# Two tiles of a gated projection interleaved, and a feed-forward weight load cut into blocks

## The chip, the cores and the metric

The kernel runs on the 8 cores of one Trainium2 chip. Cores exchange nothing: core 2b works on the first half of batch entry b, core 2b+1 on the second half with the sequence reversed. The metric is the device time in microseconds (us) of the slowest core. Engines are called PE (TensorE, matmuls), ACT (ScalarE), DVE (VectorE), POOL (GpSimd) and SP (SyncE); POOL and SP also issue DMAs.

## The reference

One block of a diffusion backbone. `D_MODEL` is 1024, `D_FF` 2816, a sequence has 4096 latent tokens.

```python
u = _modulate(_rms_norm(x, norm1_g[i]), sh1, sc1)
# _mixer: u @ w_in feeds two bidirectional scans, and ends in merge:
y_gla = _head_rms_norm(o, gla_norm_g, u.dtype) * jax.nn.silu(pp[3])
y_m = h * jax.nn.sigmoid(pp[8])
gate_gla, gate_m = jnp.split(jax.nn.sigmoid(pp[10]), 2, axis=-1)
y = gate_gla * (y_gla @ w_br_gla) + gate_m * (y_m @ w_br_mlstm)
mix = y @ w_out
# and around it:
x = x + g1 * mix
x = x + g2 * _swiglu(_modulate(_rms_norm(x, norm2_g[i]), sh2, sc2), w_ffn_in[i], w_ffn_out[i])
return _rms_norm(x, final_g)
```

The change touches the last lines of `merge` with the residual (`tail_a`) and the SwiGLU (`tail_b`).

## The kernel before

The phases follow each other with barriers between them, at which every engine waits for all work so far: modulation vectors, normed input, the scan of gated linear attention (`gla_phase`), normed input in column order, the mLSTM scan (`mlstm_phase`), `tail_a`, `tail_b`. Only the last two change.

Each engine runs its instructions in the order in which the program emits them through `op` and `k.dma`. A tile has a token (`Tok`) that remembers its last writer and its readers. An instruction that reads a tile waits for the last writer, and one that writes it waits for the last writer and for all readers. This holds for DMAs too, on the queue that issues them: `k.dma` lets POOL or SP wait before it issues. Each of the two queues also has 8 semaphores in turn, so that a DMA waits for the eighth before it.

`tail_a` (lines 931 to 1005) first loads four weight matrices on POOL, converting them from f32 to bf16: `wgt` (8 DMAs of 128x2048), `wbg`, `wbm` and `wo` (8 each of 128x1024). `load_w2` (L927) gives all DMAs of a matrix one token. Then come 16 tiles of 128 tokens, each as one straight piece of program:

- SP loads `txs` (x), `ygt` and `ymt`; each has two buffers, used by even and odd tiles.
- `norm_transpose` (L326 to L349): ACT squares (L327) and takes the root (L329), DVE inverts (L331), ACT scales (L332), PE transposes in eight pieces (L338), ACT (L343) and DVE (L347) take turns to write the eight pieces of `uTt`.
- 32 matmuls on `wgt` (L976) and 4 sigmoids (L978).
- Transposes of `ygt` and `ymt` (L961), each copied from PSUM by ACT (L963).
- 16 matmuls on `wbg` (L984), 16 on `wbm` (L991), DVE products with the gates and their sum `ysb` (L995).
- Transpose of `ysb` (L961), copy (L963), 16 matmuls on `wo` (L1000), DVE product (L1002) and residual sum with `txs` (L1004), then a store on POOL to the scratch tensor `x1_scr`.

All tiles but `txs`, `ygt`, `ymt` and `x1t` have one buffer.

`tail_b` (lines 1007 to 1060) loads `wfi` on POOL (8 DMAs of 128x5632 under one token) and then `wfo` (22 DMAs of 128x1024 under one token). It works in four groups of 512 tokens: four norms into `u2T`, 22 steps `fc` of 8+8 matmuls on two column blocks of `wfi` (L1032, L1036) with a silu (L1039) and a product into `hT` (L1040), then 8 x 22 matmuls on `wfo` (L1047) and the output. The first L1047 waits for the last DMA of `wfo`.

Of the kernel before, what the change touches and what calls it, by code (L numbers as in the profile page):

```python
# [170 lines left out]
def build(stage=9):  # L171
# [34 lines left out]
    with ExitStack() as st0:  # L206
# [724 lines left out]
        def tail_a():  # L931
            with ExitStack() as st:
# [7 lines left out]
                small = alloc(st, "tsmall", [128, 2], F32); t_small = Tok()  # L940
                uTt = alloc(st, "uTt", [128, 8, 128], BF16); t_uTt = Tok()
                ygt = [alloc(st, "ygt%d" % i, [128, D], BF16) for i in range(2)]; t_ygt = [Tok(), Tok()]
                ymt = [alloc(st, "ymt%d" % i, [128, D], BF16) for i in range(2)]; t_ymt = [Tok(), Tok()]
                yTg = alloc(st, "yTg", [128, 8, 128], BF16); t_yTg = Tok()
                yTm = alloc(st, "yTm", [128, 8, 128], BF16); t_yTm = Tok()
                gsig = alloc(st, "gsig", [128, 2048], F32); t_gsig = Tok()
                ysg = alloc(st, "ysg", [128, D], F32); t_ysg = Tok()
                tmpm = alloc(st, "tmpm", [128, D], F32); t_tmpm = Tok()
                ysb = alloc(st, "ysb", [128, D], BF16); t_ysb = Tok()
                ysT = alloc(st, "ysT", [128, 8, 128], BF16); t_ysT = Tok()  # L950
                x1t = [alloc(st, "x1t%d" % i, [128, D], F32) for i in range(2)]; t_x1t = [Tok(), Tok()]
# [13 lines left out]
                for i in range(NT_OWN):  # L965
                    b = i % 2
                    k.dma("sp", xs[b][:], x_d[i * 128:(i + 1) * 128, :], writes=[t_xs[b]])
                    k.dma("sp", ygt[b][:], ygla_scr[i * 128:(i + 1) * 128, :], reads=[t_ygla_scr[i]], writes=[t_ygt[b]])
# [4 lines left out]
                    for q in range(4):
                        pb, tpb = tbank()
                        for kc in range(8):
                            op("pe", lambda e: e.matmul(pb[:, :], lhsT=uTt[:, kc, :], rhs=wgt[:, kc, q * 512:(q + 1) * 512], start=(kc == 0), stop=(kc == 7)),  # L976
                               reads=[t_uTt, t_wgt], writes=[tpb], signal=(kc == 7))
                        op("act", lambda e: e.activation(out=gsig[:, q * 512:(q + 1) * 512], in_=pb[:, :], func=AF.Sigmoid), reads=[tpb], writes=[t_gsig])  # L978
                    tr8(ygt[b], t_ygt[b], yTg, t_yTg)
                    tr8(ymt[b], t_ymt[b], yTm, t_yTm)  # L980
                    for half in range(2):
                        pb, tpb = tbank()
                        for kc in range(8):
                            op("pe", lambda e: e.matmul(pb[:, :], lhsT=yTg[:, kc, :], rhs=wbg[:, kc, half * 512:(half + 1) * 512], start=(kc == 0), stop=(kc == 7)),  # L984
                               reads=[t_yTg, t_wbg], writes=[tpb], signal=(kc == 7))
                        op("dve", lambda e: e.tensor_tensor(out=ysg[:, half * 512:(half + 1) * 512], in0=pb[:, :], in1=gsig[:, half * 512:(half + 1) * 512], op=ALU.mult),
                           reads=[tpb, t_gsig], writes=[t_ysg])
                    for half in range(2):
                        pb, tpb = tbank()
                        for kc in range(8):  # L990
                            op("pe", lambda e: e.matmul(pb[:, :], lhsT=yTm[:, kc, :], rhs=wbm[:, kc, half * 512:(half + 1) * 512], start=(kc == 0), stop=(kc == 7)),  # L991
                               reads=[t_yTm, t_wbm], writes=[tpb], signal=(kc == 7))
                        op("dve", lambda e: e.tensor_tensor(out=tmpm[:, half * 512:(half + 1) * 512], in0=pb[:, :], in1=gsig[:, 1024 + half * 512:1536 + half * 512], op=ALU.mult),
                           reads=[tpb, t_gsig], writes=[t_tmpm])
                    op("dve", lambda e: e.tensor_tensor(out=ysb[:], in0=ysg[:], in1=tmpm[:], op=ALU.add), reads=[t_ysg, t_tmpm], writes=[t_ysb])  # L995
                    tr8(ysb, t_ysb, ysT, t_ysT)
# [155 lines left out]
```

How the kernel before makes its waits and increments, by code:

```python
    def _wait(self, e, s, v):  # L63
        if self.waited[e].get(s, 0) >= v:
            return
        self.eng[e].wait_ge(self.semh[s], v)
        self.waited[e][s] = v
        self.nwaits += 1
        self.log[e].append(("wait", s, v))
# [26 lines left out]
    def op(self, e, fn, reads=(), writes=(), signal=True):  # L96
        if e != "pe":
            exr = [t for t in reads if t.ex]
            if exr:
                writes = list(writes) + exr
        self._deps(e, reads, writes)
        ins = fn(self.eng[e])
        self.nops += 1
        if signal:
            self.cnt[e] += 1
            ins.then_inc(self.semh[e], 1)
            ticket = (e, self.cnt[e])
            self.log[e].append(("inc", e, 1, self.nops))
        else:
            assert e == "pe"
            ticket = (e, self.cnt[e] + 1)
        self._record(ticket, reads, writes)
        return ticket
# [1 line left out]
    def dma(self, q, out, in_, reads=(), writes=(), **kw):  # L115
        slots = self.dma_slots[q]
        nm = slots[self.dma_rr[q] % len(slots)]
        self.dma_rr[q] += 1
        if self.cnt[nm] > 0:
            self._wait(q, nm, self.cnt[nm])
        self._deps(q, reads, writes)
        ins = self.eng[q].dma_start(out=out, in_=in_, **kw)
        self.cnt[nm] += 16
        ins.then_inc(self.semh[nm], 16)
        self.log[q].append(("inc", nm, 16, self.nops))
        ticket = (nm, self.cnt[nm])
        self._record(ticket, reads, writes)
        self.nops += 1
        return ticket
```

## Time and profile before

| | us |
|---|---|
| median of 3 runs | 5187.5 |
| the three runs | 5168.21, 5187.5, 5249.2 |
| the profiled execution's own time | 5168.21 |
| its span on the slowest core (core 7) | 5166.6 |
| spans of the 8 cores | 5153.6 to 5166.6 |
| PE busy | 3079.7 (60%) |
| DVE busy | 1557.8 (30%) |
| ACT busy | 1545.3 (30%) |
| PE's share of the chain that ended last | 44% |
| DMA's share of that chain | 12% |

Times in the trace run from the span's start. `tail_a`'s first weight load is issued at 3711, its last instruction at 4430; `tail_b` runs from there to the end. A row of a timeline gives the start, the duration, the engine, the line, what is written and read, and in brackets how long the engine was idle before and what ended the idle time. Rows of POOL and SP named DMA_DIRECT2D are issues, not transfers; the start of one and the start of the next, where the second waits for the first, give the price of a transfer with its wait. The size in KB of a DMA is that of what it writes: a load that converts from f32 to bf16 reads twice that.

### The profile page before, as it was taken

To read this page: it belongs to the slowest core of one execution; us is meant where nothing else is said; L and a number is where in the kernel's file an instruction comes from. 1 tells how busy PE (TensorE), PEld (TensorE's weight loads), DVE (VectorE), ACT (ScalarE), POOL (GpSimd) and SP (SyncE) were. 2 spreads that over 40 slices of the span, in tenths; PEclk is the share of its full clock that TensorE was granted. 3 is DMA by queue.
4 is the path that set the end of the run, shared out by engine and by line. 5 is a ranking of instruction groups with operands and counts; after the bars stand their busy time and mean duration, and the time that the engine had idled before them with its cause. 6 is when DMAs were issued, how large, how long until landed. Compare 5 with 4: busy or idle time off the path is not lost.

```text
span 5166.6 us, 53602 instructions; the slowest of 8 cores (5153.6 to 5166.6 us)
## 1 busy us (share of the span) xinstructions
PE 3079.7 (60%) x17256; PEld 1676.4 (32%) x17256; DVE 1557.8 (30%) x3828; ACT 1545.3 (30%) x2967; POOL 260.1 (5%) x430
## 2 busy tenths in 40 slices
...
DMA packets 62086, 212.75 MB, mean 41 GB/s; under 512 B 8529, under 2 KB 8529, under 8 KB 60786
## 3 DMA queue, kind: packets, MB, share of 16 engines
...
## 4 chain that ended last, share of the span: by engine, by line
PE 44%; DVE 17%; ACT 16%; DMA 12%; issue 10%; DVEq 1%; ACTq 0%; POOL 0%; POOLq 0%; SPq 0%
PE ps L750 4%; PE ps L469 3%; PE ps L461 3%; PE ps L976 3%; DMA sb_wa<-w_ada 2%; PE ps L1032 2%; PE ps L509 2%; PE ps L1036 2%; DMA sb_wmix<-w_in 2%; PE ps L759 2%; PE ps L338 2%; PE ps L456 2%; PE ps L1000 2%; ACT sb_uT L343 2%; DMA sb_wfo<-w_ffn_out 2%
## 5 line engine op out<-in xcount | busy, mean ns | idle before, releaser
L338 PE MATMUL ps<-sb_cst,sb_xn 128*128 128x128 f32 x544 | 131.9, 424 | 438.5 <-ACT sb_xn L332 438.5
L750 PE MATMUL ps<-sb_wmix,sb_uT 128*128 128x512 bf16 x1088 | 313.0, 444 | 84.4 <-DVE sb_rr L827 51.6
L669 PE MATMUL ps<-sb_uT,sb_wmix 128*128 128x512 bf16 (+1 forms) x1152 | 298.8, 411 | 14.3 <-DVE sb_accS L682 14.3
L787 PE MATMUL ps<-sb_mv,sb_mwT 128*128 128x256 bf16 x256 | 82.8, 340 | 349.3 <-DVE sb_mwT L779 313.5
L338 PEld LDWEIGHTS ps<-sb_cst,sb_xn 128*128 128x128 f32 x544 | 106.7, 224 | 464.3 <-issue 464.3
L347 DVE TENSOR_SCALAR sb_uT<-ps,sb_scU,sb_modpp 128x128 bf16<-128x128 f32 x272 | 112.2, 413 | 357.4 <-ACT sb_uT L343 357.4
L1032 PE MATMUL ps<-sb_u2T,sb_wfi 128*128 128x512 bf16 x704 | 172.6, 390 | 69.6 <-DMA sb_wfi<-w_ffn_in 58.9
L976 PE MATMUL ps<-sb_wgt,sb_uTt 128*128 128x512 bf16 x512 | 141.8, 446 | 93.2 <-DVE sb_uTt L347 53.6
L750 PEld LDWEIGHTS ps<-sb_wmix,sb_uT 128*128 128x128 bf16 x1088 | 115.6, 112 | 248.9 <-issue 179.4
L343 ACT ACTIVATE sb_uT<-ps,sb_modpp,sb_scU 128x128 bf16<-128x128 f32 x272 | 125.3, 461 | 223.8 <-DVE sb_uT L347 126.2
L463 DVE TENSOR_TENSOR sb_kk<-ps,sb_dkk 128x512 bf16<-128x512 f32 x52 | 36.0, 692 | 509.8 <-PE ps L461 509.8
L469 PE MATMUL ps<-sb_wmix,sb_uT 128*128 128x512 bf16 x832 | 188.1, 379 | 0.0
L753 ACT CAST sb_mv<-ps 128x512 bf16<-128x512 f32 x136 | 79.5, 585 | 342.2 <-PE ps L750 342.2
L1036 PE MATMUL ps<-sb_u2T,sb_wfi 128*128 128x512 bf16 x704 | 169.3, 384 | 0.0
L1047 PE MATMUL ps<-sb_wfo,sb_hT 128*128 128x512 bf16 x704 | 155.2, 383 | 20.4 <-DMA sb_wfo<-w_ffn_out 17.1
L669 PEld LDWEIGHTS ps<-sb_uT,sb_wmix 128*128 128x128 bf16 x1152 | 114.6, 106 | 147.0 <-issue 67.6
L461 PE MATMUL ps<-sb_wmix,sb_uT 128*128 128x512 bf16 x416 | 158.2, 549 | 0.0
L456 PE MATMUL ps<-sb_gsp,sb_cst 128*128 128x512 f32 x104 | 102.2, 1085 | 88.6 <-ACT sb_gsp L452 88.6
L1040 DVE TENSOR_TENSOR sb_hT<-sb_sa,ps 128x512 bf16<-128x512 f32 x88 | 60.5, 688 | 312.5 <-PE ps L1036 307.0
L787 PEld LDWEIGHTS ps<-sb_mv,sb_mwT 128*128 128x128 bf16 x256 | 29.8, 116 | 380.1 <-issue 374.3
L806 DVE SCALAR_TENSOR_TENSOR sb_C<-sb_C,sb_scall,ps 128x256 f32<-128x256 f32 x272 | 130.2, 479 | 65.7 <-PE ps L811 41.3
L673 ACT ACTIVATE sb_accS<-ps,sb_vpp 128x512 f32<-128x512 f32 (+1 forms) x144 | 107.5, 750 | 106.4 <-PE ps L669 105.9
...
## 6 DMA issues: line engine op xcount, KB each, us to landing
sb_wa<-w_ada SPq DMA_DIRECT2D x48, 512.0 KB, 3.7
sb_xs<-x SPq DMA_DIRECT2D x32, 512.0 KB, 3.7
...
hf_scr<-sb_hfl POOLq DMA_DIRECT2D x32, 512.0 KB, 2.9
sb_hfl<-hf_scr SPq DMA_DIRECT2D x32, 512.0 KB, 3.2
...
of_scr<-sb_ofl POOLq DMA_DIRECT2D x16, 512.0 KB, 2.9
sb_ofl<-of_scr SPq DMA_DIRECT2D x16, 512.0 KB, 3.2
```

The costliest lines, as they stand in the source:

```text
L338: op("pe", lambda e: e.transpose(out=pb[:, j * 128:(j + 1) * 128], in_=xn[:, kc * 128:(kc + 1) * 128], identity=ident), reads=[t_xn, t_cst ...
L343: op("act", lambda e: e.activation(out=dst(kc), in_=pb[:, j * 128:(j + 1) * 128], func=AF.Identity, scale=scale_ap(kc), bias=bias_ap(kc)), ...
L456: op("pe", lambda e: e.matmul(pb[:, :], lhsT=MA[dr], rhs=sp[:], start=True, stop=True), reads=[t_cst, t_sp], writes=[tpb])
L461: op("pe", lambda e: e.matmul(pb[:, :], lhsT=uts(kc), rhs=wmix[:, kc, 512:1024], start=(kc == 0), stop=(kc == 7)), reads=[t_wmix, tu], wri ...
L469: op("pe", lambda e: e.matmul(pb[:, :], lhsT=uts(kc), rhs=wmix[:, kc, 1024 + half * 512:1536 + half * 512], start=(kc == 0), stop=(kc == 7 ...
L669: op("pe", lambda e: e.matmul(pb[:, 0:N], lhsT=wmix[:, kc, ci * 128:(ci + 1) * 128], rhs=uT[:, kc, c0:c0 + N], start=(kc == 0), stop=(kc = ...
L750: op("pe", lambda e: e.matmul(pb[:, :], lhsT=uts(kc), rhs=wmix[:, kc, 1024 + half * 512:1536 + half * 512], start=(kc == 0), stop=(kc == 7 ...
L806: op("dve", lambda e: e.scalar_tensor_tensor(out=C[:, h, :], in0=C[:, h, :], scalar=s_[:, 4 + h:5 + h], in1=ps[3][:, oc:oc + 256], op0=ALU ...
L976: op("pe", lambda e: e.matmul(pb[:, :], lhsT=uTt[:, kc, :], rhs=wgt[:, kc, q * 512:(q + 1) * 512], start=(kc == 0), stop=(kc == 7)), reads ...
L1032: op("pe", lambda e: e.matmul(pa[:, :], lhsT=wfi[:, kc, fc * 128:(fc + 1) * 128], rhs=u2T[:, kc, :], start=(kc == 0), stop=(kc == 7)), rea ...
L1036: op("pe", lambda e: e.matmul(pbk[:, :], lhsT=wfi[:, kc, DFF + fc * 128:DFF + (fc + 1) * 128], rhs=u2T[:, kc, :], start=(kc == 0), stop=(k ...
L1047: op("pe", lambda e: e.matmul(pb[:, :], lhsT=hT[:, fc, j * 128:(j + 1) * 128], rhs=wfo[:, fc, half * 512:(half + 1) * 512], start=(fc == 0 ...
```

## The change

Part one, `tail_a`: the tile loop becomes a generator `tile_a` with five `yield`s, that is six pieces: (0) loads and norm, (1) `wgt` and sigmoids, (2) transposes of `ygt` and `ymt`, (3) `wbg`, `wbm` and the sum, (4) transpose of `ysb`, (5) `wo`, residual and store. A loop keeps at most two generators and steps each in turn; a new one joins only where fewer than two are left. All tiles but `junk` get two buffers. Part two, `tail_b`: `wfi` is loaded in four blocks of 6, 6, 6 and 4 `fc` steps. Each block has a token of its own and 16 DMAs (8 row blocks, two column parts), and a matmul waits for the token of its block only. `wfo` is loaded as before, behind it.

```diff
-                xs = [alloc(st, "txs%d" % i, [128, D], F32) for i in range(2)]; t_xs = [Tok(), Tok()]
-                xn = alloc(st, "txn", [128, D], F32); t_xn = Tok()
...
+                two = lambda name, shape, dt: ([alloc(st, "%s%d" % (name, i), shape, dt) for i in range(2)], [Tok(), Tok()])
+                xs, t_xs = two("txs", [128, D], F32)
+                xn, t_xn = two("txn", [128, D], F32)
+                small, t_small = two("tsmall", [128, 2], F32)
+                uTt, t_uTt = two("uTt", [128, 8, 128], BF16)
...
-                for i in range(NT_OWN):
+                def tile_a(i):
                     b = i % 2
                     k.dma("sp", xs[b][:], x_d[i * 128:(i + 1) * 128, :], writes=[t_xs[b]])
                     k.dma("sp", ygt[b][:], ygla_scr[i * 128:(i + 1) * 128, :], reads=[t_ygla_scr[i]], writes=[t_ygt[b]])
                     k.dma("sp", ymt[b][:], ym_scr[i * 128:(i + 1) * 128, :], reads=[t_ym_scr], writes=[t_ymt[b]])
-                    norm_transpose(xs[b][:], t_xs[b], xn, t_xn, small, t_small, junk, t_junk,
+                    norm_transpose(xs[b][:], t_xs[b], xn[b], t_xn[b], small[b], t_small[b], junk, t_junk,
                                    lambda kc: scU[:, kc, 0:1], lambda kc: modpp[:, 0, kc, 0:1], [t_scU, t_modpp],
-                                   lambda kc: uTt[:, kc, :], t_uTt)
+                                   lambda kc: uTt[b][:, kc, :], t_uTt[b])
+                    yield
                     for q in range(4):
...
+                    yield
+                    tr8(ygt[b], t_ygt[b], yTg[b], t_yTg[b])
+                    tr8(ymt[b], t_ymt[b], yTm[b], t_yTm[b])
+                    yield
                     for half in range(2):
...
+                    op("dve", lambda e: e.tensor_tensor(out=ysb[b][:], in0=ysg[b][:], in1=tmpm[b][:], op=ALU.add), reads=[t_ysg[b], t_tmpm[b]], writes=[t_ysb[b]])
+                    yield
+                    tr8(ysb[b], t_ysb[b], ysT[b], t_ysT[b])
+                    yield
...
+                gens = [tile_a(i) for i in range(NT_OWN)]
+                cur = []
+                nxt_i = 0
+                while cur or nxt_i < NT_OWN:
+                    if nxt_i < NT_OWN and len(cur) < 2:
+                        cur.append(gens[nxt_i])
+                        nxt_i += 1
+                    cur = [g for g in cur if step_(g)]
...
-                load_w2(wfi, t_wfi, wfi_d, 0, 2 * DFF, 8)
+                t_wfib = [Tok() for _ in range(4)]
+                fcb = [0, 6, 12, 18, 22]
+                for blk in range(4):
+                    f0, f1 = fcb[blk] * 128, fcb[blk + 1] * 128
+                    for part in range(2):
+                        for kc in range(8):
+                            k.dma("pool", wfi[:, kc, part * DFF + f0:part * DFF + f1], wfi_d[kc * 128:(kc + 1) * 128, part * DFF + f0:part * DFF + f1],
+                                  writes=[t_wfib[blk]])
                 load_w2(wfo, t_wfo, wfo_d, 0, D, 22)
...
-                               reads=[t_wfi, t_u2T], writes=[tpa], signal=(kc == 7))
+                               reads=[t_wfib[min(fc // 6, 3)], t_u2T], writes=[tpa], signal=(kc == 7))
```


On PE, one pair of tiles before, each tile whole (names: `txn` the scaled input, `wgt` the gate weights, `wo` the output weights, `ysb` the gated sum):

```order
L338 MATMUL ps<-sb_cst,sb_txn 128x128 x8
L976 MATMUL ps<-sb_wgt,sb_uTt 128x512 x32
L961 MATMUL ps<-sb_identb,sb_ygt 128x128 x8
L961 MATMUL ps<-sb_identb,sb_ymt 128x128 x8
L984 MATMUL ps<-sb_wbg,sb_yTg 128x512 x16
L991 MATMUL ps<-sb_wbm,sb_yTm 128x512 x16
L961 MATMUL ps<-sb_identb,sb_ysb 128x128 x8
L1000 MATMUL ps<-sb_wo,sb_ysT 128x512 x16
L338 MATMUL ps<-sb_cst,sb_txn 128x128 x8
```

And now, from the first tile's gate matmuls (behind its own L338) to the start of the next pair (L962, L978, L988, L995, L1006 are the former L961, L976, L984, L991, L1000):

```order
L978 MATMUL ps<-sb_wgt,sb_uTt 128x512 x32
L338 MATMUL ps<-sb_cst,sb_txn 128x128 x8
L962 MATMUL ps<-sb_identb,sb_ygt 128x128 x8
L962 MATMUL ps<-sb_identb,sb_ymt 128x128 x8
L978 MATMUL ps<-sb_wgt,sb_uTt 128x512 x32
L988 MATMUL ps<-sb_wbg,sb_yTg 128x512 x16
L995 MATMUL ps<-sb_wbm,sb_yTm 128x512 x16
L962 MATMUL ps<-sb_identb,sb_ygt 128x128 x8
L962 MATMUL ps<-sb_identb,sb_ymt 128x128 x8
L962 MATMUL ps<-sb_identb,sb_ysb 128x128 x8
L988 MATMUL ps<-sb_wbg,sb_yTg 128x512 x16
L995 MATMUL ps<-sb_wbm,sb_yTm 128x512 x16
```
```order
L1006 MATMUL ps<-sb_wo,sb_ysT 128x512 x16
L962 MATMUL ps<-sb_identb,sb_ysb 128x128 x8
L1006 MATMUL ps<-sb_wo,sb_ysT 128x512 x16
L338 MATMUL ps<-sb_cst,sb_txn 128x128 x8
L978 MATMUL ps<-sb_wgt,sb_uTt 128x512 x32
```

The second tile runs one piece behind the first, and the next pair's L338 stands behind the second tile's `wo` matmuls. On ACT, the same stretch of a pair now:

```order
L980 ACTIVATE sb_gsig<-ps 128x512 x4
L327 ACTIVATE sb_tjunk,sb_tsmall<-sb_txs 128x1024
L329 ACTIVATE sb_tsmall<-sb_tsmall,sb_cvals 128x1
L332 ACTIVATE sb_txn<-sb_txs,sb_tsmall 128x1024
L343 ACTIVATE sb_uTt<-ps,sb_modpp,sb_scU 128x128 x4
L964 COPY sb_yTg<-ps 128x1024
L964 COPY sb_yTm<-ps 128x1024
L980 ACTIVATE sb_gsig<-ps 128x512 x4
```

The second tile's norm stands behind the first tile's sigmoids and ahead of its copies of `yTg` and `yTm`. On POOL, where `tail_a` meets `tail_b`:

```order
-L122 DMA sb_wfi<-w_ffn_in 128x5632 x8
+L122 DMA sb_wfi<-w_ffn_in 128x768 x48
+L122 DMA sb_wfi<-w_ffn_in 128x512 x16
 L122 DMA sb_wfo<-w_ffn_out 128x1024 x22
```

The same bytes of `wfi` go in 64 DMAs instead of 8, and `wfo` stays behind all of them. SP's order is the same as before.

## Rows read from the trace of the kernel before

**Rows 1.** DMA issues of the execution: xcount, KB each, median us from issue to landing.

```profile
sb_txs<-x SPq DMA_DIRECT2D x16, 512.0 KB, 5.3
```

**Rows 2.** The timeline of POOL from the end of `tail_a`: start, us, what, [idle before].

```profile
4430.22 0.53 POOL L122 DMA_DIRECT2D x_scr<-sb_x1t  x1 [37.01 <-DVE sb_x1t L1004]
4433.67 0.53 POOL L122 DMA_DIRECT2D sb_wfi<-w_ffn_in  x1 [2.92 <-DMA x_scr<-sb_x1t]
4453.59 0.53 POOL L122 DMA_DIRECT2D sb_wfi<-w_ffn_in  x1 [19.39 <-DMA sb_wfi<-w_ffn_in]
...
4522.03 0.53 POOL L122 DMA_DIRECT2D sb_wfi<-w_ffn_in  x1 [10.25 <-DMA sb_wfi<-w_ffn_in]
...
4534.95 0.53 POOL L122 DMA_DIRECT2D sb_wfo<-w_ffn_out  x1 [11.87 <-DMA sb_wfo<-w_ffn_out]
...
4625.33 0.53 POOL L122 DMA_DIRECT2D sb_wfo<-w_ffn_out  x1 [3.89 <-DMA sb_wfo<-w_ffn_out]
```

**Rows 3.** The timeline of PE: the first matmuls on `wfo`.

```profile
4629.59 40.80 PE L1047 MATMUL ps<-sb_wfo,sb_hT 128*128 128x512 bf16 x176 [17.09 <-DMA sb_wfo<-w_ffn_out]
```

**Rows 4.** The timeline of POOL: weight loads of `tail_a` (`wgt`, then `wbm`).

```profile
3744.38 0.53 POOL L122 DMA_DIRECT2D sb_wgt<-w_in  x1 [5.04 <-DMA sb_wgt<-w_in]
...
3755.55 0.53 POOL L122 DMA_DIRECT2D sb_wgt<-w_in  x1 [5.08 <-DMA sb_wgt<-w_in]
...
3794.76 0.53 POOL L122 DMA_DIRECT2D sb_wbm<-w_br_m  x1 [4.61 <-DMA sb_wbm<-w_br_m]
...
3816.93 0.53 POOL L122 DMA_DIRECT2D sb_wbm<-w_br_m  x1 [3.81 <-DMA sb_wbm<-w_br_m]
```

**Rows 5.** The timeline of POOL: two stores of `ym` in the phase before.

```profile
3602.40 0.53 POOL L122 DMA_DIRECT2D ym<-sb_myb  x1 [21.08 <-DVE sb_mwT L779]
3605.17 0.53 POOL L122 DMA_DIRECT2D ym<-sb_myb  x1 [2.24 <-DMA ym<-sb_myb]
```

**Rows 6.** The timeline of PE: one tile of `tail_a`, and the next one's start.

```profile
4130.89 1.94 PE L338 MATMUL ps<-sb_cst,sb_txn 128*128 128x128 f32 x8 [3.77 <-ACT sb_txn L332]
4136.40 8.85 PE L976 MATMUL ps<-sb_wgt,sb_uTt 128*128 128x512 bf16 x32 [3.57 <-DVE sb_uTt L347]
...
4147.05 3.61 PE L984 MATMUL ps<-sb_wbg,sb_yTg 128*128 128x512 bf16 x16 [0.90 <-ACT sb_yTg L963]
4150.50 3.62 PE L991 MATMUL ps<-sb_wbm,sb_yTm 128*128 128x512 bf16 x16
4156.45 0.61 PE L961 MATMUL ps<-sb_identb,sb_ysb 128*128 128x128 bf16 x8 [2.34 <-DVE sb_ysb L995]
4158.31 6.38 PE L1000 MATMUL ps<-sb_wo,sb_ysT 128*128 128x512 bf16 x16 [1.25 <-ACT sb_ysT L963]
4168.34 1.94 PE L338 MATMUL ps<-sb_cst,sb_txn 128*128 128x128 f32 x8 [3.66 <-ACT sb_txn L332]
```

**Rows 7.** The timeline of ACT: the last sigmoid of that tile.

```profile
4145.40 0.60 ACT L978 ACTIVATE sb_gsig<-ps 128x512 f32<-128x512 f32 x1 [1.13 <-PE ps L976]
```

**Rows 8.** The timeline of SP: the first load behind that tile.

```profile
4166.96 0.33 SPq L122 DMA_DIRECT2D sb_txs<-x  x1
```

**Rows 9.** Busy times by window; the column PEclk is the granted TensorE clock.

```profile
4147.00:4154.00 7.00, 6.95 (x32) 3.06 (x32) 2.08 (x3) 0.82 (x1) 0.00 (x0) 1.00 0.00 1
4158.30:4164.70 6.40, 6.38 (x16) 2.13 (x16) 0.69 (x1) 2.49 (x4) 0.00 (x0) 0.56 0.00 0
```

**Rows 10.** The timeline of ACT in `tail_b`: the square of the first norm.

```profile
4441.23 1.06 ACT L327 ACTIVATE sb_x<-sb_fx1t 128x1024 f32<-128x1024 f32 x1 [20.28 <-DMA sb_fx1t<-x_scr]
```

**Rows 11.** The timeline of PE: that norm's transposes.

```profile
4445.97 1.94 PE L338 MATMUL ps<-sb_cst,sb_fxn 128*128 128x128 f32 x8 [18.48 <-ACT sb_fxn L332]
```

**Rows 12.** PE: `wo` of tile 0, norm of tile 2, `wo` of tile 15.

```profile
3858.78 5.96 PE L1000 MATMUL ps<-sb_wo,sb_ysT 128*128 128x512 bf16 x16 [24.82 <-DMA sb_wo<-w_out]
...
3905.75 1.94 PE L338 MATMUL ps<-sb_cst,sb_txn 128*128 128x128 f32 x8 [3.66 <-ACT sb_txn L332]
...
4421.09 6.40 PE L1000 MATMUL ps<-sb_wo,sb_ysT 128*128 128x512 bf16 x16 [1.25 <-ACT sb_ysT L963]
```

More of the change, by code:

```diff
@@ L936, in tail_a @@
                 wo = alloc(st, "wo", [128, 8, D], BF16); t_wo = Tok()
-                xs = [alloc(st, "txs%d" % i, [128, D], F32) for i in range(2)]; t_xs = [Tok(), Tok()]
-                xn = alloc(st, "txn", [128, D], F32); t_xn = Tok()
                 junk = alloc(st, "tjunk", [128, D], F32); t_junk = Tok()
[L940 to L951, printed above, removed]
+                two = lambda name, shape, dt: ([alloc(st, "%s%d" % (name, i), shape, dt) for i in range(2)], [Tok(), Tok()])
[3 more added lines that the diff above has]
+                uTt, t_uTt = two("uTt", [128, 8, 128], BF16)
+                ygt, t_ygt = two("ygt", [128, D], BF16)
+                ymt, t_ymt = two("ymt", [128, D], BF16)
+                yTg, t_yTg = two("yTg", [128, 8, 128], BF16)
+                yTm, t_yTm = two("yTm", [128, 8, 128], BF16)
+                gsig, t_gsig = two("gsig", [128, 2048], F32)
+                ysg, t_ysg = two("ysg", [128, D], F32)
+                tmpm, t_tmpm = two("tmpm", [128, D], F32)
+                ysb, t_ysb = two("ysb", [128, D], BF16)
+                ysT, t_ysT = two("ysT", [128, 8, 128], BF16)
+                x1t, t_x1t = two("x1t", [128, D], F32)
                 load_w2(wgt, t_wgt, win_d, 6192, 8240, 8)
@@ L975, in tail_a @@
                         for kc in range(8):
[L976 to L980, printed above, removed]
+                            op("pe", lambda e: e.matmul(pb[:, :], lhsT=uTt[b][:, kc, :], rhs=wgt[:, kc, q * 512:(q + 1) * 512], start=(kc == 0), stop=(kc == 7)),
+                               reads=[t_uTt[b], t_wgt], writes=[tpb], signal=(kc == 7))
+                        op("act", lambda e: e.activation(out=gsig[b][:, q * 512:(q + 1) * 512], in_=pb[:, :], func=AF.Sigmoid), reads=[tpb], writes=[t_gsig[b]])
+                    yield
+                    tr8(ygt[b], t_ygt[b], yTg[b], t_yTg[b])
+                    tr8(ymt[b], t_ymt[b], yTm[b], t_yTm[b])
+                    yield
                     for half in range(2):
@@ L983, in tail_a @@
                         for kc in range(8):
[L984 to L987, printed above, removed]
+                            op("pe", lambda e: e.matmul(pb[:, :], lhsT=yTg[b][:, kc, :], rhs=wbg[:, kc, half * 512:(half + 1) * 512], start=(kc == 0), stop=(kc == 7)),
+                               reads=[t_yTg[b], t_wbg], writes=[tpb], signal=(kc == 7))
+                        op("dve", lambda e: e.tensor_tensor(out=ysg[b][:, half * 512:(half + 1) * 512], in0=pb[:, :], in1=gsig[b][:, half * 512:(half + 1) * 512], op=ALU.mult),
+                           reads=[tpb, t_gsig[b]], writes=[t_ysg[b]])
                     for half in range(2):
```

22 lines of the change are left out of this document (13 added, 9 removed).

## The prediction

> **What bounds the kernel.** I read the clocks and spans of all cores first: the eight lie within 13 us of each other at the same mean clock, so one core stands for all. Only the last two phases change, so I read their chain of waits and their timelines. `tail_a` and `tail_b` have different limits.
>
> In `tail_b`'s first group the limit is POOL's queue of weight loads. Every `wfi` load waits for the one before it, since all write under one token; from the first issue at 4433.67 to the second `wfo` issue at 4534.95 there are 101.3 us of nothing but transfers [rows 2]. Then 20 periods follow up to 4625.33, 4.52 us each, and the last landing releases the first L1047, for which PE had been idle 17.09 us with all its feed-forward steps done [rows 2, 3]. The reader is to see that PE's work there has 17 us of slack and the queue none.
>
> In `tail_a`, once the weights are in, the limit is latency within a tile: 37.45 us from one L338 to the next, with PE idle 3.57 + 0.90 + 2.34 + 1.25 + 3.66 = 11.7 us of it in five waits for ACT and DVE [rows 6]. The idle time also costs clock: the 16 matmuls on `wo` take 6.38 us in a window with a granted clock of 0.56, near the 1.2 GHz level, after idle gaps of 2.34 and 1.25 us; the 32 on `wbg` and `wbm`, after a gap of 0.90 only, run at 1.00 (2.4 GHz), 3.45 us per 16 [rows 6, 9].
>
> **Part one: the interleaved tiles.** Nothing is added or removed; PE, ACT and DVE instructions of two tiles alternate. I put a pair on a time axis, with the first tile's L338 at 0.
>
> - First tile: gate matmuls at 5.5, its last sigmoid ends at 15.1 (4145.40 + 0.60 - 4130.89) [rows 6, 7].
> - The second tile's norm stands behind these sigmoids on ACT. From a norm's square to its L338 with a table load on the way: 4445.97 - 4441.23 = 4.74 us [rows 10, 11]. So L338 of the second tile is at 19.8. PE gets nothing else before it, idle from about 14.3: the interleaving leaves that hole. ACT's copies of `yTg`, `yTm` are queued behind this norm too, but PE reaches their readers later anyway.
> - Second tile's gate matmuls 5.5 later, at 25.3, for 8.8: until 34.1. Then `wbg`, `wbm` of the first tile until 41.0 (2 x 3.45), with their ACT copies long done; transposes of the second tile until 41.9.
> - `ysb` of the first tile is ready 5.95 us after the `wbm` matmuls start (4156.45 - 4150.50) [rows 6]: 37.55 + 5.95 = 43.5. PE idles 1.6, transposes until 44.0, runs `wbg` and `wbm` of the second tile until 50.9, and then the first tile's `wo`, whose wait is now covered, until 54.4 = E.
> - The second tile's `ysb` transposes follow directly; 1.86 us later (4158.31 - 4156.45) comes its `wo`, at 56.3. It has a gap ahead of it, so I take it slow, 6.38: until 62.6.
> - The next pair's norm is a new wait. Its `txs` buffer is free only after the first tile's residual sum, and SP issues the load 8.65 us after the start of a slow `wo`, that is 2.27 after its end [rows 6, 8]. Before, this load ran a tile ahead; now it is needed at once. It takes 5.3 us [rows 1], then the norm 4.74: E + 12.3 = 66.7. The way over PE gives 62.6 + 3.65 = 66.3. SP's loads of `ygt` and `ymt` queue behind `txs`, and are not needed for 20 us more.
>
> So a pair takes 66.7 instead of 74.9. Bounds: 63.5 if `txs` comes in time and all matmuls run fast (56.3 + 3.5 + 3.65); 69.6 if the 1.6 us gap turns one batch of 16 slow (+2.9). No run shows a gap of 1.6 us; 1.25 with 2.34 just before it went slow, 0.90 didn't. I stay in the middle.
>
> The start: tile 1's first four pieces now run while the loads of `wbm` and `wo` still go on, so the first `wo` matmuls start at 3858.78 as before, and end at 3864.7; the next pair's L338 is at 3864.7 + 12.3 = 3877.0, where it was at 3905.75: 28.7 gained [rows 12]. Six periods more: 4277.2. The last pair: 56.3 to its last `wo`, and 9.1 from there to the last store (4430.22 - 4421.09) [rows 2, 12]: 4342.6 instead of 4430.2. **Gain 88 us**, with the bounds 109 and 67.
>
> **Part two: the split load.** The bytes are the same; 8 serial DMAs become 64 serial ones, because the 16 of a block again share a token. What counts is the price of one small transfer with its wait. Loads of 512 KB took 5.59 us each, of 256 KB 4.43 [rows 4]. Half the bytes saved only 1.15 us. The same slope, 0.0045 us per KB, gives 4.14 us for 192 KB (128x768) and 3.85 for 128 KB (128x512), an estimate from these rows. Sum: 48 x 4.14 + 16 x 3.85 = 260.3. Between blocks no wait stands, so two loads run at once: the pair of the last `wfi` and first `wfo` took 12.92 us where 11.41 + 4.52 would be 15.93 [rows 2], 3 us saved, three times: -9.0. The very first load took 19.92 against a mean of 11.41 for the next six, beside SP's loads of `fx1t`; these stay, +8.5. The last boundary adds 12.92 - 11.41 = 1.5. That makes 261.3 to the second `wfo` issue, against 101.3: **160 us lost**. What follows, 20 periods and a landing, is unchanged.
>
> What the split gives is PE's earlier start: block 0 lands after 16 x 4.14 + 8.5 = 75 us, where the whole `wfi` landed after some 100. That is worth nothing, since the first L1047 waits for the last `wfo`. The fourth block lands near 257, its four steps of 3.45 us end near 271, and `wfo` lands near 261.3 + 20 x 4.52 + 4.3 = 356: PE's slack grows from 17 to some 85 us. Late next is only this queue; POOL's output stores behind it were waiting for L1047 anyway.
>
> Bounds of the price: stores of 128 KB without conversion, back to back, 2.77 us [rows 5], the nearest small transfer but in the other direction: 64 x 2.77 + 1.5 - 101.3 = +77. Above, nothing smaller than 256 KB should cost more than 4.52 beside compute: 64 x 4.52 + 10.0 - 101.3 = +198. I take 4.1 because the 256 KB loads do the same thing, on the same queue with the same conversion. The Trainium skill, "DMA: Bandwidth & Descriptors", "Anatomy of one DMA — SWDGE (gpsimd) path", gives a POOL-issued DMA as about 2.0 us plus bytes over 436 GB/s, and warns against small ones ("Batch DMAs to ≥1 MiB" in "Bandwidth"). By that fit, with the bytes read, a load here costs 2.9 or 2.6 us and part two +90; for `wfo` it gives 3.2 where the trace has 4.52, so it reads low here, while its warning agrees with the slope above.
>
> **Sum:** 160 - 88 = +72 us on the profiled execution's own 5168.2 (span 5166.6): 5240. The three runs lie between 5168 and 5249, the median 19 above the profiled one. I put the forecast for the median a little above, at **5245**.
>
> **Rivals.**
> A (forecast): small loads at 3.8 to 4.5 us, `tail_a` gains 82 to 100: +40 to +110. Chance 0.62.
> B, not slower: the price of a load falls much more steeply below 256 KB than between 512 and 256, and comes near the stores' 2.77. Then 77 - 88 = -11, at best 77 - 109 = -32: 5136 to 5157. It decides once the mean price is under 2.93 us (64p = 101.3 + 88 - 1.5). For it: the stores. Against it: from 512 to 256 KB the price fell by only 1.15 us, and to reach 2.77 it would have to fall by 1.7 over the next 128. Chance 0.18. The fit of the Trainium skill's page "DMA: Bandwidth & Descriptors" puts the whole at 90 - 88 = +2, at the edge of this case; no run so far shows a converting load as small as these.
> C: small loads cost as much as 256 KB ones, since conversion and issue are all of it, and a gap turns matmuls slow in each pair: 198 - 67 = +131, 5299. Chance 0.13.
> D: interleaving gains only the 29 us at the start, because the second tile's norm behind the sigmoids and the late `txs` take back what is covered: 160 - 29 = +131, 5299. Against it stands the sum above, in which both are counted. Chance 0.07.
>
> The range goes from 5165, which leaves out the lower part of B, to 5315, which holds C and D with the median's offset. About 2% (104 us) can be told from no change. Faster by more needs more than both lower bounds give: 0.02. Slower by more is C, D and a tail of A, less their milder parts: 0.18. Within: 0.80.
>
> **What would show it.** In the profile after: POOL's `wfi` issues 4.1 us apart, 64 of them over some 260 us; the first L1047 some 356 us after `tail_b`'s first issue instead of 196, after an idle time of PE near 85 us; in `tail_a` L338 pairs 66.7 us apart, with an idle gap of about 5 us ahead of the second L338 and `txs` as what ACT waits for at a pair's start; `wbg`/`wbm` and the first `wo` of a pair at full clock. The forecast fails if the issues stand under 3 us apart, or if L1047 starts before the last `wfo` has landed.

## The result, and the profile after

The ratio to before is 1.0112, with a 95% interval of 1.0078 to 1.0147: some 58 us slower. The median of 13 runs is 5334.3 us, against 5187.5 for 13 runs of before. In many runs, of these kernels and of those below, the cores of one die or of both had a lower granted clock and took longer; the ratio and all times that follow leave such runs out, and of a trace taken in one the other die's cores are read. The changed kernel's times in the ratio are 5228.7 to 5247.9 us. The profiled execution has a span of 5235.1 us on core 3, 68.5 more than before's.

The timeline of POOL in the changed kernel, from the last store of `tail_a` to the last `wfo` load, against [rows 2]:

```profile
4346.50 0.53 POOL L122 DMA_DIRECT2D x_scr<-sb_x1t  x1 [4.78 <-DVE sb_x1t L1010]
4349.95 0.53 POOL L122 DMA_DIRECT2D sb_wfi<-w_ffn_in  x1 [2.92 <-DMA x_scr<-sb_x1t]
4358.38 0.54 POOL L122 DMA_DIRECT2D sb_wfi<-w_ffn_in  x1 [7.90 <-DMA sb_wfi<-w_ffn_in]
...
4411.92 0.53 POOL L122 DMA_DIRECT2D sb_wfi<-w_ffn_in  x1 [3.74 <-DMA sb_wfi<-w_ffn_in]
4415.84 1.05 POOL L122 DMA_DIRECT2D sb_wfi<-w_ffn_in  x2 [3.40 <-DMA sb_wfi<-w_ffn_in]
4420.89 0.53 POOL L122 DMA_DIRECT2D sb_wfi<-w_ffn_in  x1 [3.99 <-DMA sb_wfi<-w_ffn_in]
...
4561.33 0.53 POOL L122 DMA_DIRECT2D sb_wfi<-w_ffn_in  x1 [3.03 <-DMA sb_wfi<-w_ffn_in]
...
4597.04 0.53 POOL L122 DMA_DIRECT2D sb_wfi<-w_ffn_in  x1 [3.41 <-DMA sb_wfi<-w_ffn_in]
...
4602.57 0.53 POOL L122 DMA_DIRECT2D sb_wfo<-w_ffn_out  x1 [4.48 <-DMA sb_wfo<-w_ffn_out]
```

The 13 periods from 4358.38 to 4411.92 are 4.12 us each (192 KB), the 10 from 4561.33 to 4597.04 are 3.57 (128 KB). Nearly all of each is waiting for the load before. One period of the last block, from 4551.36 to 4557.77, took 6.41 us; the trace names nothing that ended it. Only where a block ends do two issues stand together. From the first issue to the second `wfo` issue it takes 252.6 us, before 101.3.

The timeline of PE over the same time, without the fast rows between; each block's first step waits for its loads, and the first L1076 (the former L1047) for `wfo`, against [rows 3]:

```profile
4419.66 3.57 PE L1061 MATMUL ps<-sb_u2T,sb_wfi 128*128 128x512 bf16 x8 [32.35 <-DMA sb_wfi<-w_ffn_in]
...
4481.69 3.57 PE L1061 MATMUL ps<-sb_u2T,sb_wfi 128*128 128x512 bf16 x8 [38.27 <-DMA sb_wfi<-w_ffn_in]
...
4543.24 3.57 PE L1061 MATMUL ps<-sb_u2T,sb_wfi 128*128 128x512 bf16 x8 [38.08 <-DMA sb_wfi<-w_ffn_in]
...
4600.85 3.57 PE L1061 MATMUL ps<-sb_u2T,sb_wfi 128*128 128x512 bf16 x8 [34.20 <-DMA sb_wfi<-w_ffn_in]
...
4696.81 40.70 PE L1076 MATMUL ps<-sb_wfo,sb_hT 128*128 128x512 bf16 x176 [79.24 <-DMA sb_wfo<-w_ffn_out]
```

PE does start earlier, 70 us after the first `wfi` issue instead of 100, and then waits 79.24 us ahead of L1076 instead of 17.09. L1076 stands 346.9 us after the first `wfi` issue, before 195.9: **+150.9**.

One pair of tiles in `tail_a` on PE, against [rows 6]:

```profile
4220.62 1.94 PE L338 MATMUL ps<-sb_cst,sb_txn 128*128 128x128 f32 x8 [6.66 <-ACT sb_txn L332]
...
4240.95 1.94 PE L338 MATMUL ps<-sb_cst,sb_txn 128*128 128x128 f32 x8 [5.38 <-ACT sb_txn L332]
...
4270.23 3.62 PE L1006 MATMUL ps<-sb_wo,sb_ysT 128*128 128x512 bf16 x16
4273.68 0.61 PE L962 MATMUL ps<-sb_identb,sb_ysb 128*128 128x128 bf16 x8
4275.54 3.61 PE L1006 MATMUL ps<-sb_wo,sb_ysT 128*128 128x512 bf16 x16 [1.25 <-ACT sb_ysT L964]
4285.54 1.94 PE L338 MATMUL ps<-sb_cst,sb_txn 128*128 128x128 f32 x8 [6.38 <-ACT sb_txn L332]
```

The first `wo` batch starts with no wait. Two long gaps remain, one ahead of either L338: 5.10 to 5.38 us at the second tile's, and 5.6 to 7.5 at the first tile's, a mean of 6.6 over the seven pair starts. What stands behind the gap at a pair's start shows in ACT's waits of `tail_a` (who waited for whom, us in total, times, the longest):

```profile
ACT sb_tjunk L327 <- DMA sb_txs<-x: 41.0, 7, 6.7
```

From 3885.34, the first start of a pair behind the weight loads, to 4285.54, the last, there are six pairs, of 66.7 us in the mean and of 64.9 to 69.2 singly. From the first `wo` matmul at 3868.62 to the last store at 4346.50 it takes 477.9 us, before 571.4 (3858.78 to 4430.22): **-93.6**. With +150.9 that is +57.4, all three from the unrounded times. The other 11 us of the two spans' difference are 9.0 from phases that both kernels have alike (the first `wgt` issue stands at 3720.16 on this core, before at 3711.15 on core 7), 0.8 in the loads of `tail_a` and 1.3 behind the first L1076.

### The profile page after: what moved, and what is told of

The parts are those of the page before. It is cut to its first block, busy times and chain, and to the rows that moved or that the text cites. A ratio compares the mean times of both kernels' runs of the same rounds, so it can differ in the third digit from the quotient of the medians.

```text
span 5235.1 us, 53733 instructions; the slowest of 8 cores (5215.3 to 5235.1 us)
## 1 busy us (share of the span) xinstructions
PE 3049.9 (58%) x17256; PEld 1677.3 (32%) x17256; DVE 1559.1 (30%) x3828; ACT 1546.0 (30%) x2967; POOL 289.7 (6%) x486
## 4 chain that ended last, share of the span: by engine, by line
PE 42%; DVE 17%; ACT 15%; DMA 15%; issue 10%; DVEq 1%; ACTq 0%; POOL 0%; POOLq 0%; SPq 0%
PE ps L750 4%; DMA sb_wfi<-w_ffn_in 4%; PE ps L469 3%; PE ps L461 3%; DMA sb_wa<-w_ada 2%; PE ps L978 2%; PE ps L1061 2%; PE ps L509 2%; PE ps L1065 2%; DMA sb_wmix<-w_in 2%; PE ps L759 2%; PE ps L338 2%; PE ps L456 2%; ACT sb_uT L343 2%; DMA sb_wfo<-w_ffn_out 2%
## 5 line engine op out<-in xcount | busy, mean ns | idle before, releaser
L338 PE MATMUL ps<-sb_cst,sb_xn 128*128 128x128 f32 x544 | 132.0, 424 | 438.4 <-ACT sb_xn L332 438.4
L787 PE MATMUL ps<-sb_mv,sb_mwT 128*128 128x256 bf16 x256 | 82.8, 340 | 349.7 <-DVE sb_mwT L779 313.8
L338 PEld LDWEIGHTS ps<-sb_cst,sb_xn 128*128 128x128 f32 x544 | 106.7, 223 | 464.2 <-issue 464.2
L1076 PE MATMUL ps<-sb_wfo,sb_hT 128*128 128x512 bf16 x704 | 155.1, 383 | 82.6 <-DMA sb_wfo<-w_ffn_out 79.2
L978 PE MATMUL ps<-sb_wgt,sb_uTt 128*128 128x512 bf16 x512 | 140.8, 444 | 72.1 <-DMA sb_wgt<-w_in 37.6
L669 PEld LDWEIGHTS ps<-sb_uT,sb_wmix 128*128 128x128 bf16 x1152 | 114.6, 106 | 145.7 <-issue 65.4
L1068 ACT ACTIVATE sb_sa<-ps 128x512 f32<-128x512 f32 x88 | 52.5, 597 | 357.2 <-PE ps L1061 357.2
```

The costliest lines, as they stand in the source:

```text
L338: op("pe", lambda e: e.transpose(out=pb[:, j * 128:(j + 1) * 128], in_=xn[:, kc * 128:(kc + 1) * 128], identity=ident), reads=[t_xn, t_cst ...
L669: op("pe", lambda e: e.matmul(pb[:, 0:N], lhsT=wmix[:, kc, ci * 128:(ci + 1) * 128], rhs=uT[:, kc, c0:c0 + N], start=(kc == 0), stop=(kc = ...
L978: op("pe", lambda e: e.matmul(pb[:, :], lhsT=uTt[b][:, kc, :], rhs=wgt[:, kc, q * 512:(q + 1) * 512], start=(kc == 0), stop=(kc == 7)), re ...
L1076: op("pe", lambda e: e.matmul(pb[:, :], lhsT=hT[:, fc, j * 128:(j + 1) * 128], rhs=wfo[:, fc, half * 512:(half + 1) * 512], start=(fc == 0 ...
```

## The experiments

Whole times are those of single runs, to be set against 5228.7 to 5247.9 us for the changed kernel; stages are read from the traces.

### Each part alone

`e1_interleave_only` has the new `tail_a` and the old `tail_b`; `e2_split_only` the old `tail_a` and the new `tail_b`.

```diff
 # e1_interleave_only, against the changed kernel
-                t_wfib = [Tok() for _ in range(4)]
-                fcb = [0, 6, 12, 18, 22]
...
+                load_w2(wfi, t_wfi, wfi_d, 0, 2 * DFF, 8)
```

> Part one alone: the interleaved tail_a, with wfi loaded in 8 DMAs as before. If the two parts simply add, this is faster than before by what tail_a saved in the trace of the changed kernel (477.9 us from the first wo matmul to the last store, where before took 571.4): -94 us, some 5074 us, ratio 0.982, and the first L1047-like matmul on wfo stands 196 us after the first wfi issue. A rival, that the split load bought something back for tail_b that the interleaving alone would lose, would put it above 5100.

Measured: ratio 0.9824 (0.9795 to 0.9853), runs of 5084 to 5099 us. In its trace on core 4 the stretch from the first `wo` matmul to the last store is 477.6 us, and the first `wfo` matmul stands 190.5 us after the first `wfi` issue. So the interleaving alone gains some 90 us, and needs nothing from the split. The slowest of the three runs, 5098.7 us, is hardly under the rival's threshold of 5100, the other two are at 5084 and 5086; what speaks against the rival is the stage, for with the old loads `tail_b` reaches its first `wfo` matmul as early as before.

```diff
 # e2_split_only, against the kernel before
-                load_w2(wfi, t_wfi, wfi_d, 0, 2 * DFF, 8)
+                t_wfib = [Tok() for _ in range(4)]
+                fcb = [0, 6, 12, 18, 22]
...
```

> Part two alone: tail_a as before, wfi in 64 loads. If the price of a small load with its wait is all, wfo's first matmul stands 347 us after the first wfi issue instead of 196, so +151 us, some 5320 us, ratio 1.029. A rival, that the loads are slow because of traffic that the interleaved tail_a leaves behind, would give less than +100.

Measured: ratio 1.0366 (1.023 to 1.0502), a wide interval, because it rests on only two runs, of 5341.3 and 5399.7 us. The first is the better guide: the cores of the first die took 5321 to 5340 us in all six runs. By it alone the ratio would be 1.031, where 1.029 was expected. In the profiled execution the first die's cores have spans of 5327.5 to 5332.5, 161 to 166 above before's slowest. On its core 0 the first `wfo` matmul stands 351.8 us after the first `wfi` issue. The loss is all there with the old `tail_a`; the rival falls. The two parts add up within the intervals: -1.8% and +3.7% (2.3 to 5.0) make +1.9%, and both together measured +1.1%; by stages, -93.8 and +156 us.

### What makes the small loads dear

```diff
 # e4_two_blocks, against the changed kernel
-                t_wfib = [Tok() for _ in range(4)]
-                fcb = [0, 6, 12, 18, 22]
-                for blk in range(4):
+                t_wfib = [Tok() for _ in range(2)]
+                fcb = [0, 11, 22]
+                for blk in range(2):
```

> The changed kernel with wfi in 2 blocks, 32 serial loads of 128x1408 (352 KB) instead of 64. One size changed. The slope between the 256 KB and 512 KB loads gives 4.9 us a load, 32 x 4.9 + 8 = 163 us to the second wfo issue instead of 253: -90 us against the changed kernel, some 5146 us, about 20 below before. If the size of the pieces cost and not their number, the 352 KB loads would take 352/192 of 4.1 us, 7.5 us each, and the time would stay near 5236.

Measured: ratio 0.9958 (0.9941 to 0.9975), runs of 5151 to 5164. On core 2 the second `wfo` issue stands at 4514.25, the first `wfi` issue at 4350.52: 163.7 us, where 163 was expected. The timeline of POOL there, at the start:

```profile
4350.52 0.53 POOL L122 DMA_DIRECT2D sb_wfi<-w_ffn_in  x1 [2.90 <-DMA x_scr<-sb_x1t]
4362.66 0.53 POOL L122 DMA_DIRECT2D sb_wfi<-w_ffn_in  x1 [11.62 <-DMA sb_wfi<-w_ffn_in]
4367.94 0.53 POOL L122 DMA_DIRECT2D sb_wfi<-w_ffn_in  x1 [4.74 <-DMA sb_wfi<-w_ffn_in]
...
4431.02 1.05 POOL L122 DMA_DIRECT2D sb_wfi<-w_ffn_in  x2 [4.34 <-DMA sb_wfi<-w_ffn_in]
```

The 14 periods from 4362.66 to 4431.02 are 4.88 us each: that is the price of 352 KB, where 192 KB cost 4.12. Nearly twice the bytes cost 0.8 us more, so the number of serial loads costs far more than their bytes. Two blocks still lose: the same kernel with `wfi` uncut (`e1_interleave_only`) took 5084 to 5099 us.

```diff
 # e3_own_tokens, against the changed kernel
-                t_wfib = [Tok() for _ in range(4)]
+                t_wfib = [[[Tok() for _ in range(8)] for _ in range(2)] for _ in range(4)]
+                t_wfok = [Tok() for _ in range(22)]
...
-                                  writes=[t_wfib[blk]])
+                                  writes=[t_wfib[blk][part][kc]])
...
-                               reads=[t_wfib[min(fc // 6, 3)], t_u2T], writes=[tpa]
+                               reads=[t_wfib[min(fc // 6, 3)][0][kc], t_u2T], writes=[tpa]
```

> The changed kernel, but each of the 64 wfi and 22 wfo loads has a token of its own, so POOL waits only for the eighth load before and the loads overlap. Bytes, sizes and order stay. Theory 1 (the serial wait costs, not the size): 16.9 MB written at the 190 GB/s that single large loads reach while they move is about 90 us; then PE sets the pace, norms to 45, 76 us of feed-forward steps, so the first matmul on wfo about 123 us after the first wfi issue instead of 347: -224 us, some 5010 us. Theory 2 (small pieces of 1.5 KB per partition are slow in themselves): the loads keep near 55 GB/s and the time stays within 30 us of the changed kernel's 5236.

Measured: 5010.1 us, a single run, where before has 5175.8 to 5186.6 in the same comparison. The timeline of POOL in its trace (core 4), then that of PE:

```profile
4348.49 4.24 POOL L122 DMA_DIRECT2D sb_wfi<-w_ffn_in  x8 [2.91 <-DMA x_scr<-sb_x1t]
...
4393.12 0.53 POOL L122 DMA_DIRECT2D sb_wfi<-w_ffn_in  x1 [0.63 <-DMA sb_wfi<-w_ffn_in]
4394.92 0.53 POOL L122 DMA_DIRECT2D sb_wfi<-w_ffn_in  x1 [1.26 <-DMA sb_wfi<-w_ffn_in]
...
4457.34 0.53 POOL L122 DMA_DIRECT2D sb_wfo<-w_ffn_out  x1 [1.17 <-DMA sb_wfo<-w_ffn_out]
```
```profile
4391.31 3.57 PE L1063 MATMUL ps<-sb_u2T,sb_wfi 128*128 128x512 bf16 x8 [3.58 <-DVE sb_u2T L347]
...
4471.39 38.15 PE L1078 MATMUL ps<-sb_wfo,sb_hT 128*128 128x512 bf16 x176 [1.22 <-DVE sb_hT L1071]
```

Eight loads are issued at once, later ones 1 to 2 us apart. The last of the same 64 and 22 loads is issued 108.9 us after the first, in the changed kernel 342.5 (at 4692.43), and the first `wfo` matmul stands 122.9 us after the first `wfi` issue, where 123 was expected. It waits for DVE's last product, no longer for a DMA: PE sets the pace. Theory 2 is refuted; the price of a small load was its serial wait.

```diff
 # e10_unsplit_own_tokens, against e3_own_tokens
-                for blk in range(4):
...
+                t_wfik = [Tok() for _ in range(8)]
+                for kc in range(8):
+                    k.dma("pool", wfi[:, kc, :], wfi_d[kc * 128:(kc + 1) * 128, :], writes=[t_wfik[kc]])
```

> The kernel with a token for each load, but wfi again in 8 DMAs of 128x5632. It tells what the split is worth once the loads overlap. Eight loads in flight at the 167 GB/s that the 64 small ones reached end together near 70 us; PE could have started at 43. So PE's steps end near 148, the first matmul on wfo stands 149 us after the first wfi issue instead of 123: +26 us against that kernel, some 5036 us. If the split has no worth even then, the two are within 5 us.

Measured: 5049.8 us and 5070.2, against 5010.1 with the split: the direction is as expected, the size larger. Its timelines of POOL, whose next issues wait for the eight landings, and of PE (core 6):

```profile
4352.92 4.25 POOL L122 DMA_DIRECT2D sb_wfi<-w_ffn_in  x8 [2.95 <-DMA x_scr<-sb_x1t]
4371.25 0.53 POOL L122 DMA_DIRECT2D sb_wfo<-w_ffn_out  x1 [14.08 <-DMA sb_wfi<-w_ffn_in]
4380.88 0.53 POOL L122 DMA_DIRECT2D sb_wfo<-w_ffn_out  x1 [9.10 <-DMA sb_wfi<-w_ffn_in]
...
4434.17 0.53 POOL L122 DMA_DIRECT2D sb_wfo<-w_ffn_out  x1 [8.47 <-DMA sb_wfi<-w_ffn_in]
```
```profile
4374.22 1.94 PE L338 MATMUL ps<-sb_cst,sb_fxn 128*128 128x128 f32 x8 [7.47 <-ACT sb_fxn L332]
4383.94 1.94 PE L338 MATMUL ps<-sb_cst,sb_fxn 128*128 128x128 f32 x8 [7.77 <-ACT sb_fxn L332]
...
4424.78 0.58 PE L1060 MATMUL ps<-sb_u2T,sb_wfi 128*128 128x512 bf16 x1 [8.24 <-DMA sb_wfi<-w_ffn_in]
4433.77 0.59 PE L1060 MATMUL ps<-sb_u2T,sb_wfi 128*128 128x512 bf16 x1 [8.41 <-DMA sb_wfi<-w_ffn_in]
```

The large loads land one after the other, 8 to 10 us apart, the last 81 us after the first issue at 4352.92, not 70, and the first step's eight matmuls take them as they land; the norms beside them are 9.4 to 10.0 us apart where they were some 8. The first `wfo` matmul stands at +159.2 us, 36 later than with the split. So the split is worth some 36 us once the serial wait is gone; while the wait stands it only costs.

### What is left in a pair of tiles

```diff
 # e5_txs4, against the changed kernel (and xs[i % 4] for xs[b] in tile_a)
-                xs, t_xs = two("txs", [128, D], F32)
+                xs = [alloc(st, "txs%d" % i, [128, D], F32) for i in range(4)]; t_xs = [Tok() for _ in range(4)]
```

> The changed kernel with four txs buffers instead of two, so the load of x for the next pair no longer waits for the first tile's residual sum. Theory 1 (the late load is a wait of its own at each pair's start): the idle time of PE ahead of a pair's first L338 falls from a mean of 6.6 us to the 3.7 of before, 7 times 3 us, -20 us against the changed kernel, some 5215 us. Theory 2 (DVE's queue behind the second tile's residual sum ends last anyway): under 5 us.

Measured: runs of 5225 to 5228. In the trace the gap ahead of a pair's first L338 is 3.65 to 3.77 us in all seven, as theory 1 has it; a pair takes (4273.60 - 3888.18) / 6 = 64.2 us, and the first `wo` to the last store 460.8 us, -17.1. Of this, the whole time shows less, some 9 us between the two profiled executions: in this one weight loads took 2.6 us longer ahead of `tail_a`'s first `wo` and 2.7 ahead of `tail_b`'s first `wfo` matmul, and the first `wgt` issue stands 2.1 us later.

```profile
4139.02 3.61 PE L1006 MATMUL ps<-sb_wo,sb_ysT 128*128 128x512 bf16 x16 [1.25 <-ACT sb_ysT L964]
4146.29 1.44 PE L338 MATMUL ps<-sb_cst,sb_txn 128*128 128x128 f32 x8 [3.65 <-ACT sb_txn L332]
```

```diff
 # e6_start_together, against the changed kernel
-                    if nxt_i < NT_OWN and len(cur) < 2:
+                    while nxt_i < NT_OWN and len(cur) < 2:
```

> The changed kernel, but both tiles of a pair start in the same step, so the second norm stands ahead of the first tile's sigmoids. Theory 1 (the norm queued behind the sigmoids makes the 5.1 us hole of PE): on a pair's axis L338 of the second tile at 8, gate matmuls 10 to 26, both branches until 41, wo until 51.5, the next pair 12.3 after the first wo's end at 48: 60.3 us a pair instead of 66.7, -42 us, some 5193 us. Theory 2 (PE's slower clock behind the longer first gap and the two tiles waiting side by side take it back): within 10 us of the changed kernel.

Measured: 5194.1 and 5196.3 us. A pair takes (4246.16 - 3890.80) / 6 = 59.2 us, the stretch to the last store 429.5 us, -48.4. One pair on its PE (core 1):

```profile
4067.66 1.94 PE L338 MATMUL ps<-sb_cst,sb_txn 128*128 128x128 f32 x8 [8.49 <-ACT sb_txn L332]
4075.59 1.94 PE L338 MATMUL ps<-sb_cst,sb_txn 128*128 128x128 f32 x8 [5.99 <-ACT sb_txn L332]
4077.32 16.12 PE L978 MATMUL ps<-sb_wgt,sb_uTt 128*128 128x512 bf16 x64
...
4112.00 7.07 PE L1006 MATMUL ps<-sb_wo,sb_ysT 128*128 128x512 bf16 x32
4127.12 1.94 PE L338 MATMUL ps<-sb_cst,sb_txn 128*128 128x128 f32 x8 [8.05 <-ACT sb_txn L332]
```

The second norm still makes PE wait 5.99 us, but this covers the first tile's wait for `uTt` too: all 64 gate matmuls follow without a gap. The hole of 5.1 us in the changed kernel is thus the emission order on ACT. The gap at the pair's start grew to 8 us, since less work hides the late `txs`; `e11_all` below, which takes the late `txs` away, brings it back to 3.7 to 3.9.

```diff
 # e7_stagger3, against the changed kernel
+                it = 0
...
-                    if nxt_i < NT_OWN and len(cur) < 2:
+                    if nxt_i < NT_OWN and it % 3 == 0:
                         cur.append(gens[nxt_i])
                         nxt_i += 1
+                    it += 1
```

> The changed kernel, but a new tile joins every third step, so that tiles overlap by halves without end and there is no start of a pair. By the same durations: L338 to gate matmuls 5.5, gate matmuls to 14.4, wo of the tile before to 18, and 12.8 from there to the next L338 (late txs load and norm, beside the branches of the tile before): 30.8 us a tile instead of 33.4, -36 us, some 5200 us. If the late load of txs grows with more traffic, nothing is gained.

Measured: 5220.8 and 5223.6 us. The period is as expected, (4288.93 - 3889.85) / 13 = 30.7 us a tile against 33.35, but the stretch to the last store is 459.3 us, only -18.6. The trace has the terms: 13 periods give 34.5 us; the third tile starts 18.4 us behind the first `wo` instead of 16.7, since less of the second tile was done under the weight loads (1.7 back); and the last tile, which has no partner, takes 41.8 us from its L338 to the last store where the changed kernel, counted from the same place by its mean period, has 27.6 (14.2 back). I had left out the end.

### All of it together

```diff
 # e8_own_all, against e3_own_tokens (and t_wgt[kc], t_wbg[kc], t_wbm[kc], t_wo[kc] in the matmuls)
-                k.dma("pool", dst[:, kc, 0:c1 - c0], src[kc * 128:(kc + 1) * 128, c0:c1], writes=[t_dst])
+                k.dma("pool", dst[:, kc, 0:c1 - c0], src[kc * 128:(kc + 1) * 128, c0:c1], writes=[t_dst[kc]])
```

> The kernel with a token for each wfi and wfo load, and now also one for each load of wgt, wbg, wbm and wo in tail_a. From the first wgt issue to the first wo matmul it took 147.5 us there. The 10.5 MB written at 167 GB/s are 63 us; behind wgt's 25 us the first tile's pieces up to wo need some 40, so the first wo matmul stands about 65 us after the first issue: -82 us, some 4928 us. If tail_a's start is bound by the two tiles' own latency instead, it gains 60 or less.

Measured: runs of 4940.8 to 4973.1 us, where `e3_own_tokens` had 5010.1. The first `wo` matmul stands at 3804.12, the first `wgt` issue at 3721.34: 82.8 us instead of 147.5, where 65 was expected. On its PE (core 1):

```profile
3740.87 0.59 PE L978 MATMUL ps<-sb_wgt,sb_uTt 128*128 128x512 bf16 x1 [3.98 <-DMA sb_wgt<-w_in]
...
3759.33 8.08 PE L978 MATMUL ps<-sb_wgt,sb_uTt 128*128 128x512 bf16 x25 [3.02 <-DMA sb_wgt<-w_in]
...
3804.12 3.62 PE L1006 MATMUL ps<-sb_wo,sb_ysT 128*128 128x512 bf16 x16
```

The eight `wgt` loads end 38 us after the first issue, not 25, beside the tile loads and the first `wbg` loads; the two tiles' own 45 us follow, and no weight load is waited for behind it. The sum was right in kind, but put the landing too early.

```diff
 # e11_all, against e8_own_all: the edits of e5_txs4 and e6_start_together
```

> The former kernel (all loads with tokens of their own) plus both tiles of a pair starting together and four txs buffers. Starting together made a pair 59.2 us, with 8.3 us of idle time ahead of its first L338; four buffers make that 3.7, so 54.6 us a pair instead of 66.7: 7 times 12, -84 us against the former kernel, some 4845 us, ratio to before about 0.937. If the two edits overlap, 7 times 7.5 us, some 4875 us.

Measured: 4863.8, 4864.2 and 4865.7 us. That comparison has no time of before to set against them; against its fastest elsewhere, 5167.9, they are 0.941, without an interval. A pair takes (4142.72 - 3923.55) / 4 = 54.8 us (core 2), where 54.6 was expected; the whole is 19 us above the 4845 expected. Two of its pair starts:

```profile
3923.55 1.94 PE L338 MATMUL ps<-sb_cst,sb_txn 128*128 128x128 f32 x8 [3.94 <-ACT sb_txn L332]
3931.48 1.94 PE L338 MATMUL ps<-sb_cst,sb_txn 128*128 128x128 f32 x8 [5.99 <-ACT sb_txn L332]
...
3978.22 1.94 PE L338 MATMUL ps<-sb_cst,sb_txn 128*128 128x128 f32 x8 [3.77 <-ACT sb_txn L332]
```

It beats both kernels, by some 370 us the changed one.

## Why the prediction was right, point by point

**The split load** was the step that decided, at +160; the trace has +150.9. The prices, estimated at 4.14 and 3.85 us for 192 and 128 KB, were 4.12 and 3.57. A boundary between blocks saved 3.2 us where 3.0 was put (the pair at 4415.84 took 5.05 instead of two by 4.12). The excess of the first load was 4.3 us, not 8.5; why it shrank was not tested. That the price is the serial wait the prediction only argued; `e3_own_tokens` shows it, and `e4_two_blocks` that the number of loads counts.

**PE's earlier start is worth nothing** because `wfo` ends last: confirmed, with an idle time of 79.24 us instead of 85.

**The interleaved tiles** were put at -88; the trace has -93.6, `e1_interleave_only` some 90 alone. Of the 6 us, 1.5 are at the start (the second pair's L338 stands 16.7 us after the first `wo`, not 18.2) and 4.4 in the last pair (61.0 us from its L338 to the last store, not 65.4). The pair's 66.7 us were met as a mean, but not by their terms; that these errors cancel to the tenth is luck. The second `wo` batch ran at full clock, 3.61 us where 6.38 was put; in return the first tile's gate matmuls ran 8.8 to 10.0 us where 8.85 was put (the second tile's 7.1 to 9.8), and `txs` took 5.8 us, a median, not 5.3. The chain over `txs` sets the end of the pair, as the sum had it with 0.4 us of lead over PE's; with a fast `wo` the lead is 3 us, of which `e5_txs4` gets back 2.5 a pair. Both remaining gaps were foretold in their places, and each goes by its cause: `e5_txs4` shortens the one to 3.7 us, `e6_start_together` covers other waits with the other.

**The rivals.** B needed a mean price under 2.93 us; the trace has 4.0. By the fit of the Trainium skill, "DMA: Bandwidth & Descriptors", section "Anatomy of one DMA — SWDGE (gpsimd) path", the two sizes cost 2.9 and 2.6 us, an estimate. The trace's 4.12 and 3.57, of loads that convert and are waited for one by one on eight busy cores, differ, and decide. The prediction's +90 by that fit, and its +198 for C, leave out the 9 us saved at the boundaries that its own sum has; with them they are +81 (an estimate too) and +189. The Trainium skill's advice to batch, on the same page in "Bandwidth", agrees with `e4_two_blocks`, where 352 KB cost 4.88 us and 192 KB 4.12. C's price of 4.52 and D's lack of gain did not come.

The sum of +72 against +57.4 in the two stages is an error of some 15 us: 9 in the loads and 6 in the tiles. The forecast itself came closer than its sum, and that is luck: +72 was put on the profiled execution's 5168.2 us, and only 5 of the 19 us up to the median were added, so that 5245 over 5187.5 is 1.0111, next to the measured 1.0112. The change is smaller than the 2% that the prediction said could be told from none; that it is slower rests on the interval, 1.0078 to 1.0147, and on the stages.
